# Keys of B transposed once, gate columns inside bq's items, paired products, direct signals and new orders in a hybrid trunk kernel

**Trace summary.** The page is one execution under the profiler, slowest core; times in us unless marked ns, Lnnn a source line. Parts: engine busy times, 40 slices in busy tenths (PEclk is TensorE's granted clock), DMA queues, the critical chain, the costliest instruction groups (busy, mean ns, idle before and its releaser), DMA issues.

```text
span 188.7 us, 3730 instructions; the slowest of 8 cores (185.0 to 188.7 us)
## 1 busy us (share of the span) xinstructions
PE 180.1 (95%) x1180; PEld 122.8 (65%) x1180; DVE 93.9 (50%) x183; ACT 68.1 (36%) x151; POOL 27.9 (15%) x48
## 2 busy tenths in 40 slices
PE   6599999999999999999998999999999999999893
PEld 6478887756687678878575356346844588944561
DVE  0257874868676867485112898835444000123401
ACT  3276760276343246653106526343050214100000
POOL 5100000343523000050001781010000000010000
PEclk9969999999999999999999999999999999999999
DMA  4999999999369970799999699999999999999912
GB/s 95 234 340 321 349 326 339 337 325 340 130 212 280 304 321 0 215 266 274 361 339 346 222 293 280 308 360 347 328 339 333 342 332 347 342 335 333 350 41 56
DMA packets 8259, 53.51 MB, mean 284 GB/s; under 512 B 944, under 2 KB 1200, under 8 KB 2224
## 3 DMA queue, kind: packets, MB, share of 16 engines
q1 hardware_dynamic: 7792, 52.62, 85.6%
q10 hardware_dynamic: 448, 0.66, 1.1%
HBM read 53.01 MB, written 0.26 MB: 282 GB/s over the span
## 4 chain that ended last, share of the span: by engine, by line
PE 92%; DMA 4%; ACT 1%; issue 1%; DVE 0%; ACTq 0%; DVEq 0%
PE PS L1205 12%; PE PS L1156 10%; PE PS L1383 8%; PE PS L1209 6%; PE PS L1211 6%; PE PS L1210 6%; PE PS L1217 5%; PE PS L1278 5%; PE PS L1281 4%; PE PS L1284 4%; PE PS L1161 4%; PE PS L1172 4%; DMA xw_sb<-xw 4%; PE PS L1166 2%; PE PS L1188 2%; PE PS L1365 2%
## 5 line engine op out<-in xcount | busy, mean ns | idle before, releaser
L1205 PE MATMUL PS<-ring,ho 128*64 128x512 f32 x96 | 22.8, 601 | 0.0
L1156 PE MATMUL PS<-ring,ho 128*64 128x256 f32 x160 | 18.5, 382 | 0.0
L1156 PEld LDWEIGHTS PS<-ring,ho 128*64 128x64 f32 x160 | 11.0, 137 | 6.4 <-issue 1.5
L1383 PE MATMUL PS<-WT,home_h 128*128 128x256 f32 x64 | 14.5, 382 | 0.0
L732 ACT ACTIVATE Pr<-PS,st 128x512 f32<-128x512 f32 x12 | 8.2, 686 | 17.1 <-DVE st L1011 11.6
L547 POOL TENSOR_TENSOR st<-st,half_pow 128x4 f32<-128x4 f32 (+2 forms) x11 | 14.0, 1272 | 1.6
L1383 PEld LDWEIGHTS PS<-WT,home_h 128*128 128x128 f32 x64 | 11.9, 190 | 3.1 <-issue 1.6
L1209 PE MATMUL PS<-kv_hi,hT_hi 128*128 128x512 f32 x32 | 13.0, 406 | 0.0
L815 DVE TENSOR_TENSOR kv_lo<-ring,kv_hi 128x512 fp32r<-128x512 f32 x16 | 10.6, 686 | 4.4 <-ACT kv_hi L630 3.8
L1205 PEld LDWEIGHTS PS<-ring,ho 128*64 128x64 f32 x96 | 6.3, 136 | 10.0 <-issue 9.9
L1211 PE MATMUL PS<-kv_hi,hT_lo 128*128 128x512 f32 x32 | 12.7, 396 | 0.0
(11 more groups left out here) (254 smaller groups left out, 330.1 us busy)
## 6 DMA issues: line engine op xcount, KB each, us to landing
ring<-wst SPq DMA_DIRECT2D x40, 1024.0 KB, 13.2
home_h<-wst SPq DMA_DIRECT2D x3, 1024.0 KB, 16.3
ring<-xw SPq DMA_DIRECT2D x2, 1024.0 KB, 15.5
home_kv<-wst SPq DMA_DIRECT2D x2, 1024.0 KB, 18.9
xw_sb<-xw SPq DMA_DIRECT2D x3, 512.0 KB, 9.7
misc_sb<-misc SPq DMA_DIRECT2D x1, 800.0 KB, 19.1
xw_sb<-xw SPq DMA_DIRECT2D x1, 536.0 KB, 6.9
w_sb<-w SPq DMA_DIRECT2D x1, 256.0 KB, 19.2
```

The costliest lines, as they stand in the source:

```text
L1156: ins = pe.matmul(bank[rows_(m), 0:HB], ho[:, k, HALO:QH], w[:, o:o + HB], start=k == 0, stop=k == NK - 1)
L1205: ins = pe.matmul(bank[rows_(n), :], ho[:, k, HALO:QH], w[:, o:o + BW], start=k == 0, stop=k == NK - 1)
L1383: ins = pe.matmul(PS[:, a, i * AH * Q:(i + 1) * AH * Q], x_, WT[:, t, :, :].rearrange("p h q -> p (h q)"), start=t == 0, stop=t == NT - 1)
```

**Timings so far.**

| | before |
|---|---|
| median of 3 executions | 189.0 us (188.81 to 189.68) |
| the profiled execution's own time | 190.22 us |
| its span, slowest core (core 4) | 188.7 us |
| spans of the 8 cores | 185.0 to 188.7 us |
| TensorE / VectorE / ScalarE / GpSimd busy | 95% / 50% / 36% / 15% |
| moved by DMA | 53.51 MB, mean 284 GB/s |

**Task.**

```python
h = rms_norm(x, norm_g)
z = h @ w_in
aq, ak, av, ag, bq, bkv, bbg, bg, cu, cg, mg = split(z)
# A: differential attention, 4 heads x 2 maps of 64
ya = (rms_norm(diff_attention(rms_norm(aq), rms_norm(ak), av, lam), a_subln_g) * 0.2 * silu(ag)) @ w_branch[0]
# B: 8 heads of 64 in 2 groups; compressed, selected (S) and sliding-window (W) keys
qb = rms_norm(bq, b_q_g); gates = sigmoid(bbg)               # bbg: 8 heads x 3
k_cmp = rms_norm(silu(blocks(kv[0,0]) @ phi_w1) @ phi_w2, b_k_g[0])   # 31 compressed keys a group
k_slc, k_win = rms_norm(kv[1,0], b_k_g[1]), rms_norm(kv[2,0], b_k_g[2])
ob = gates[0]*attend(qb, k_cmp) + gates[1]*attend(qb, k_slc) + gates[2]*attend(qb, k_win)
yb = (ob * silu(bg)) @ w_branch[1]
yc = (pool_mixer(cu, c_w, c_scale) * silu(cg)) @ w_branch[2]
out = x + sum(sigmoid(mg[i]) * y for i, y in enumerate((ya, yb, yc))) @ w_out
```

**Change tried.**

- The weights of B's gates (`bbg`, 2 x 12 columns) move from the `misc` load into bq's two items, which become 2048 + 96 wide, get homes of their own outside the ring and are loaded right after `misc`. The products `own bq` are 268 columns wide and the step `bbg` on TensorE falls away.
- B's normalised keys are written once; `ktr sw` has 2 transposes a tile instead of 4. ScalarE and VectorE drain them by group, and GpSimd copies the high part to the upper partitions (`kdup`). Scores of S and W wait for all four copies.
- `rrow` and the compressed scores (`csc`) become pairs on the two 64-column halves; `csc` is float32 instead of a high and a low part, with one more copy of the queries (`QF`) on ScalarE and VectorE.
- `osum` makes the halo row sums of all columns at once; GpSimd raises them to the power, and the steps `odiag` and `orow` on VectorE and TensorE fall away.
- The first load is cut in two, `WARM` is 15 instead of 14, a consumer's semaphore is raised by the producing instruction where it had been raised by an extra one behind it, and the four lists are new.

```diff
-WARM = 14
+WARM = 15
@@ loads
+                if i == 0:
+                    sp.dma_start(xw_sb[:, 0:NHEAD + SEQ], xw_in[:, 0:NHEAD + SEQ]).then_inc(xw_loaded[0], 16)
+                    sp.dma_start(xw_sb[:, NHEAD + SEQ:NHEAD + 2 * SEQ], xw_in[:, NHEAD + SEQ:NHEAD + 2 * SEQ]).then_inc(sw0_loaded, 16)
+                    return
...
             sp.dma_start(misc[:, :], misc_in).then_inc(misc_done, 16)
+            for i, home in enumerate((home_bq0, home_bq1)):
+                sp.dma_start(home[:, :], bq_in[i]).then_inc(bq_in_done[i], 16)
@@ GpSimd
+                elif kind == "kdup":
+                    wait_hi(pool, ("ktr", "sw", a))
+                    pool.tensor_copy(K1[DK:P, :, a * P:(a + 1) * P], K1[0:DK, :, a * P:(a + 1) * P].bitcast(F32)).then_inc(k_doubled, 1)
@@ ScalarE, ktd sw
-                        act.activation(K1[:, :, t * P:(t + 1) * P], tr_bank.rearrange("p (b s) -> p b s", b=4), ACT.Copy).then_inc(tr_hi, 1)
+                        for g in range(G):
+                            ins = act.activation(of_group(K1, 0, g, t), tr_keys(g), ACT.Copy)
+                        ins.then_inc(tr_hi, 1)
@@ VectorE, one of the direct signals
-                    link(ins)
-                    dve.sem_inc(t2_half, 1)
+                    ins.then_inc(t2_half, 1)
@@ TensorE
+                if c == "bq":
+                    for k in range(4 * i, 4 * i + 4):
+                        for m in range(2):
+                            o = ((k % 4) * 2 + m) * (HB + NG)
+                            ins = pe.matmul(bank[rows_(m), 0:HB + NG], ho[:, k, HALO:QH], w[:, o:o + HB + NG], start=k == 0, stop=k == NK - 1)
...
-                elif kind == "bbg":
-                    for k in range(NK):
-                        for g in range(G):
-                            ins = pe.matmul(bank[rows_(g), 0:NG], ho[:, k, HALO:QH], bbg_w[:, k, g * NG:(g + 1) * NG], start=k == 0, stop=k == NK - 1)
...
                     for i in range(2):
-                        ins = pe.matmul(tr_bank[0:QH, 2:4], sqo[:, i, :], ones[:, 0:2], start=i == 0, stop=i == 1)
+                        for m in range(2):
+                            ins = pe.matmul(tr_bank[rows_(m), 2:2 + QH], ones[:, 0:DK], sqo[:, i, :], start=i == 0, stop=i == 1)
...
-                    pe.matmul(tr_bank, ones[:, :], diag.rearrange("p t s -> p (t s)"), start=True, stop=True).then_inc(tr_made, 1)
+                    for m in range(2):
+                        ins = pe.matmul(tr_bank[rows_(m), 0:HB], ones[:, 0:DK], d[:, m * HB:(m + 1) * HB], start=True, stop=True)
...
-                        transposes(step, blocks(kn[:, t * BW:(t + 1) * BW], 4))
+                        transposes(step, blocks(kn[:, t * BW:t * BW + HB], 2))
...
+                        pe.wait_ge(k_doubled, NT)
...
-                        pe.matmul(o, QA[:, i, :], KC1[:, kc], start=True, stop=False)
-                        ins = pe.matmul(o, QB[:, i, :], KC2[:, kc], start=False, stop=True)
+                        for m in range(2):
+                            ins = pe.matmul(PS[rows_(m), B_SC, i * CP:(i + 1) * CP], QF[:, i, rows_(m)], KC[:, kc], start=True, stop=True)
...
-                elif kind == "orow":
-                    for m in range(2):
-                        ins = pe.matmul(tr_bank[rows_(m), 0:QH], ones[0:QH, rows_(m)], odiag, start=True, stop=True)
```

More of the change, by code:

```diff
@@ L21 @@
 ITEM = 2048
+BQ_ITEM = ITEM + 4 * 2 * 12
 PE_ORDER = """
[L25 to L32, removed]
+    kv sw 0, kv sw 1, kv sw 2, kv sw 3, kv sw 4, kv sw 5, kv sw 6, osum, own bq.0, own bq.1, sums, kv sw 7, rrow, own aq.0,
@@ new lines @@
+    qtr bq, cmp 0, cmp 1, ktr sw 0, own ag.0, own ag.1, own aq.1, ktr sw 1, cmp 2, ktr sw 2, cmp 3, ktr sw 3, own bg.0,
+    own cg.0, qtr aq, sc 4, kv ak 0, own bg.1, sc 5, kv ak 1, pt 4, sc 6, kv ak 2, pt 5, own cg.1, gtr bg, sc 7, kv ak 3, pt 6,
+    sc 8, kv ak 4, pt 7, kv ak 5, pv 0, own mg0.0, own ph.0, sc 9, kv ak 6, kv ak 7, pt 8, sc 10, own mg0.1, own mg0.2, pt 9,
+    own mg0.3, own ph.1, sc 11, own ph.2, ktr ak 0, ktr ak 1, own mg1.0, own ph.3, ktr ak 2, pt 10, own mg1.1, ktr ak 3, pt 11,
@@ L33 @@
+    own mg1.2, htr, sc 0, sc 1, phi2, own mg1.3, pv 1, kctr, own cu.0, csc, own mg2.0, own cu.1, sc 2, cpt, sc 3, pt 1,
+    own mg2.1, own mg2.2, ctr, pv 2, own mg2.3, pt 3, gtr cg, px 0, px 1, px 2, px 3, cw, pva, own wb2.0, own wb2.1, own wb1.0,
+    otr, own wb1.1, own wb0.0, own wb0.1, mtr 0, own wb0.2, own wo.0, mtr 1, own wo.1, own wo.2, own wo.3
 """
 ACT_ORDER = """
-    x 0, ssq 0, split sw 1, ssq 1, x 1, x 2, ssq 2, split sw 2, split sw 3, x 3, ssq 3, x 4, x 5, split sw 4, split sw 5, ssq 4,
@@ L41 @@
-    ptd 11, htr, phi2, drain mg1, ex 0, ex 1, kctr, csc, drain cu, cpt, ex 2, ex 3, pxd 0, ctr, pxd 1, drain mg2, gtr cg, pxd 2,
-    pxd 3, oas, otd, xr, mtr 0, mtr 1, out 0, out 1
+    x 0, ssq 0, x 1, split sw 1, x 2, split sw 2, ssq 1, split sw 3, ssq 2, ssq 3, x 3, x 4, split sw 4, split sw 5, ssq 4,
+    ssq 5, x 5, split sw 6, x 6, ssq 6, x 7, split sw 7, sso, ssq 7, drain bbg, qs bq, consts, kd sw 0, rrow, split cmp 0,
+    kd sw 1, split cmp 1, qtd bq, split cmp 2, kd sw 2, kd sw 3, ktd sw 0, split cmp 3, drain ag, qs aq, ktd sw 1, ktd sw 2,
@@ new lines @@
+    split ak 0, ktd sw 3, split ak 1, split ak 2, qtd aq, split ak 3, cmpd 0, ex 4, ex 5, drain bg, split ak 4, ptd 4, ptd 5,
+    ex 6, split ak 5, drain cg, gtr bg, cmpd 1, ex 7, ptd 6, split ak 6, ex 8, split ak 7, ptd 7, ex 9, kd ak 0, kd ak 1, ptd 8,
+    kd ak 2, kd ak 3, ptd 9, ex 10, ex 11, drain mg0, ktd ak 0, ktd ak 1, late, drain ph, ktd ak 2, ptd 10, ktd ak 3, ptd 11,
+    htr, phi2, ex 0, drain mg1, ex 1, kctr, csc, ex 2, ex 3, drain cu, cpt, ctr, drain mg2, pxd 0, pxd 1, pxd 2, gtr cg, pxd 3,
@@ L43 @@
+    oas, otd, xr, mtr 0, mtr 1, out 0, out 1
 """
 DVE_ORDER = """
[L45 to L52, removed]
+    split sw 0, x 0, split sw 1, x 1, x 2, split sw 2, split sw 3, ssum 0, x 3, x 4, split sw 4, split sw 5, ssum 1, x 5,
@@ new lines @@
+    split sw 6, x 6, ownh, sso, ssum 2, split sw 7, osum, consts, x 7, sums, qs bq, rdiag, qn bq, ks sw 0, split cmp 0,
+    split cmp 1, kn sw 0, qtd bq, gates, split cmp 2, ks sw 1, kn sw 1, ks sw 2, split cmp 3, ks sw 3, ktd sw 0, kn sw 2, qs aq,
+    kn sw 3, ktd sw 1, masks, ktd sw 2, qn aq, split ak 0, split ak 1, ktd sw 3, cmpd 0, cmpd 1, mx 4, gate ag, ps 4,
+    split ak 2, mx 5, qtd aq, ps 5, split ak 3, gate bg, mx 6, split ak 4, ps 6, split ak 5, mx 7, gate cg, mx 8, ps 7,
+    split ak 6, split ak 7, xb 0, drain pv0, ps 8, mx 9, ks ak 0, ks ak 1, pool 0, mx 10, ps 9, ks ak 2, kn ak 0, pool 1,
@@ L71, in parse, with hybrid_trunk @@
     return out
-def hybrid_trunk(nc, xw_in, wst, misc_in, w2_in, late_in, xr_in, out):
+def hybrid_trunk(nc, xw_in, wst, bq_in, misc_in, w2_in, late_in, xr_in, out):
     D, SEQ = 1024, 512
@@ L106, in hybrid_trunk @@
     KV_ALL = len(kv_tiles)
-    CHUNK_KINDS = ("own", "bbg", "pv", "pva", "cw")
+    CHUNK_KINDS = ("own", "pv", "pva", "cw")
     chunks = []
@@ L114, in hybrid_trunk @@
                 chunks.append(c)
-    SMALL = [c for c in chunks if c in ("bbg", "pva", "cw") or c[:2] == "pv"]
+    SMALL = [c for c in chunks if c in ("pva", "cw") or c[:2] == "pv"]
     TANHS = [s[1] for s in ACTS if s[0] == "drain" and s[1] in ("ag", "bg", "cg", "ph")]
@@ L122, in dve_drains @@
         for s in DVES:
-            if s[0] == "qn":
+            if s == ("qn", "aq"):
                 yield s[1]
-            elif s[0] == "drain" and s[1] in ("ph", "cw", "pv0", "pv1", "pv2"):
+            elif s[0] == "drain" and s[1] in ("cw", "pv0", "pv1", "pv2"):
                 yield s[1]
@@ L155, in hybrid_trunk @@
     assert all(u_jobs.index(u + 1) == u_jobs.index(u) + 1 for u in (0, 2))
-    hi_jobs = [s for s in tr_jobs if s[0] in ("ktr", "qtr", "kctr")]
+    hi_jobs = [s for s in tr_jobs if s[0] in ("ktr", "qtr")]
     S0, W0 = AH, AH + HPG
@@ L220, in hybrid_trunk @@
         X = sb("X", [P, LP, 2, G * CP], F32)
+        early = ExitStack()
+        sb("end_of_xw", [P, NHEAD], F32, early)
+        home_bq0 = sb("home_bq0", [P, BQ_ITEM], F32, early)
+        early.close()
         WT = sb("WT", [P, NT, AH, Q], F32)
@@ L253, in hybrid_trunk @@
         o_ += 2 * DK
-        kcn2 = T2f[0:G * CP, o_:o_ + 2 * DK]
-        o_ += 2 * DK
+        kcn2 = T2f[0:G * CP, o_:o_ + DK]
+        o_ += DK
         PTc = T2f[:, o_:o_ + 2 * P].rearrange("p (a q) -> p a q", a=2)
@@ L258, in hybrid_trunk @@
         Pc = T2f[:, o_:o_ + P]
-        m_ = [0, NK * QH, NK * QH + NK * 2 * NG, misc_in.shape[1]]
-        xoh, bbg_w, rows = (misc[:, a:b] for a, b in zip(m_, m_[1:]))
-        xoh, bbg_w = xoh.rearrange("p (k t) -> p k t", k=NK), bbg_w.rearrange("p (k n) -> p k n", k=NK)
+        xoh, rows = misc[:, 0:NK * QH].rearrange("p (k t) -> p k t", k=NK), misc[:, NK * QH:]
         inv = w2_sb[:, 2 * NH * DK:].rearrange("p (g t) -> p g t", g=4)
@@ L288, in hybrid_trunk @@
         c_in = sem("c_in")
```

(98 more changed lines are left out.)

164 lines of the change are left out of this document (72 added, 92 removed).

**Forecast.** TensorE was taken to set the end, busy for 180.1 us of 188.7. Work taken off it, 2.5 us together, and 0.6 us at the start gave a forecast of 185.9 us, between 184.1 and 188.3 us.

**After the run.** The edit saved 1.4% of the run time.

| | before | after |
|---|---|---|
| median | 189.12 us (188.81 to 189.68, 5 runs) | 186.76 us (186.12 to 191.66, 5 runs) |
| ratio, 95% interval | | 0.986 (0.985 to 0.988) |
| span of the profiled execution, slowest core | 188.7 us | 184.6 us |
| median span of the 8 cores | 186.3 us | 183.4 us |
| TensorE busy, median of the cores | 178.85 us | 175.93 us |

The kernel is 1.4% faster: 2.4 us by the medians, 2.6 us by the ratio.

The account below looks back on a forecast made before the run.

Parts of the forecast that it names:

- The sum of the pieces: TensorE: work taken off it was to save 2.5 us together and come back nearly in full.
- The gate columns: TensorE: 32 matmul records taking 1.11 us become twelve more columns on bq, costing 0.2 us; about 0.9 us saved.
- The 1/rms row: TensorE: 512 columns taking 1.10 us become two 256-column halves side by side, about 0.5 us; 0.55 us saved.
- The key transposes: TensorE: transposes of B's keys go from four to two a tile, saving 0.9 us.
- The compressed scores and the row sums of the own rows: TensorE: dropped own-row broadcast and grown halo sum nearly cancel, as do the compressed scores; 0.2 us saved, an estimate.
- The start: First key tile: split first load and added warm-up pair shorten the 2.3 us wait; 0.6 us likeliest, up to 2 us.
- The new orders: The engines' orders of work: counted as nothing.
- the strongest way to a slower kernel: TensorE, sliding-window keys to first scores: new orders or waiting for four key copies stall it; 4.5 us gives 190.4 us; slower 0.07.
- Side steps on other engines: Key copies to the upper partitions and one more query copy: they lie on engines with 50% load or less.
- The direct signals: Signals sent directly: counted as nothing.

**Why the prediction was right, and where it was not.**

The kernel went from 189.1 to 186.8 us, a ratio of 0.986 (0.985 to 0.988). The forecast was 185.9 us in a range of 184.1 to 188.3 us, and faster: right in direction and range, 0.9 us too low.

**Main cause.** The change takes 2.85 us of work off TensorE, which is busy for 95% of the span. Shown: with the changed kernel's lists, loads and signals kept and 2.5 us of TensorE's old work put back (separate gate columns, four transposes a key tile, a 512-column 1/rms row, the compressed scores twice), the ratio to before was 1.001 (0.999 to 1.003). On the slowest core the whole gain was gone. In its trace this core also waited 1.7 us for weights near the end, which no other core did; on the middle core the 2.5 us of put-back work took 2.1 of 2.8 us away, and about half of the other 0.7 us is work that wasn't put back (the row sums of the own rows above all).

**The sum of the pieces** was forecast at 2.5 us and is 2.85 us by the traces, start to next start on core 4; TensorE's busy time fell by 2.9 us, from 178.85 to 175.93 us (medians of the cores). The gate columns cost 0.96 us and cost 0.10 us now as twelve more columns of bq (3.52 to 3.62 us), a saving of 0.86 us where 0.9 us was forecast. The 1/rms row went from 1.03 to 0.48 us, as forecast. The key transposes saved 0.7 us where 0.9 us was forecast: half the records took more than half of the time (1.67 us for 16 transposes, 0.97 us for 8). The compressed scores and the row sums of the own rows had been counted as 0.2 us together, as nearly cancelling; they saved 0.48 and 0.26 us. So one term was too large by 0.2 us and one too small by 0.5 us.

**New waits** had no term in the sum. On every core two waits of 0.6 us went, and one of 1.1 to 1.2 us and one of 0.6 us came, about 0.5 us more; 2.85 us of work less this is close to the 2.4 to 2.6 us by which the time fell.

That two products with 64-column operands run side by side is what two of the pieces rest on, the 1/rms row and the compressed scores, and the traces show it: four records of 256 columns on the two halves hold the engine for 0.48 us, two of 512 columns on the whole array for 1.03 us. The Trainium skill, page "TensorE: Matmul & The Clock Gate", section "Part 3: Packing small matmuls — row/col tiling", says that where the operands fill only a part of the array, several matmuls can run in it at the same time on different tiles; the trace agrees.

**The start** was the step that failed. The forecast took 0.6 us, and up to 2 us, from a first load cut in two and a longer warm-up, because the slowest core of one traced execution began late and ran its first matmuls at a granted clock of 0.60. With the old start put back the ratio was 0.986 (0.984 to 0.989), the same as with the new one within about 0.6 us, and the first key matmul still began at 6.0 to 7.6 us. In a version of the kernel before with less work on TensorE and the old start it began at 6.2 to 7.9 us. The trace had shown one execution, and one of 190.22 us where the others took 188.81 to 189.68 us. Without this term the same sum gives 189.0 - 2.5 = 186.5 us, within 0.3 us of what was measured; that this is so close is in part luck, as the work saved was 0.35 us more than forecast and the new waits took about as much.

**The new orders** were counted as nothing. As a gain on their own that nearly holds: new lists with the old work gave 1.001 on the slowest core, and at most some 0.35 us of gain beyond the work on the middle one. But the saved work needs them. With the old lists, the changed kernel had TensorE busy for only 176.8 us and still took 1.003 (1.001 to 1.005) of the time before: 2.6 us of idle time between 13 and 60 us stood in the place of the work. Two waits on core 7 show the ways. TensorE came early to a projection whose weights had not landed (1.4 us), while the loads moved 299 to 356 GB/s. And the bank of A's queries was drained late (1.5 us), because a key copy of 0.81 us stood ahead of their power on GpSimd, and that power took 1.86 us where others of its size took 1.0 us, for a reason that no run shows. Two moves in the old lists that treat these two waits brought back 1.1 us (0.4 to 1.8) of the 3.1 us; the rest is not assigned. The forecast had named stalls between the sliding-window keys and the first scores as the strongest way to a slower kernel, but had them come from the new orders or from the wait for the key copies; they came with the old ones, and the new lists kept them away. The kernel before with 2.3 us of work merely left out became 1.5 us faster (0.9 to 2.0) under its old lists, so the whole gain was lost only together with the new steps, homes and signals; no run separates these.

**Side steps on other engines** were forecast to cost nothing. Under the new lists no wait of TensorE behind its start is put down to GpSimd, though GpSimd's busy time rose from 27.9 to 44.5 us; under the old lists a key copy was part of a wait of 1.5 us. The direct signals weren't tried alone; with the old work under the new lists, they, the new start and the lists together came to 0.1% on the slowest core, with an interval of 0.2% to either side.

**What is left on the table.** TensorE now waits 1.1 to 1.2 us on every core for WT, the attention weights of A in transposed form. With 2.5 us of work put back ahead of A's last scores the wait was still 1.1 to 1.2 us, so it belongs to the chain from these scores to WT and not to the work ahead of it. No run tried to shorten it.

**What to carry to other kernels.**

Where one engine is busy for 95% of the span, work taken off it can be summed piece by piece, start to next start, and came back almost in full here (2.4 to 2.6 of 2.85 us); but only if the order of the work and the arrival of the data can follow, so after such a cut look for new waits at the first place that is reached early, and re-order there. Ask of a delay that one profiled execution shows at its start whether a second execution shows it too, before counting its removal as a gain: here three of eight cores started their first key product at 8.7 to 9.0 us in one execution, and in the traces of two other kernels with the same start none did so later than 7.9 us. A step that is cheap on an idle engine still belongs behind whatever that engine does for the critical one.

**What the runs showed of the hardware.**

Raising 128x80 values to a power on GpSimd took 13.3 us, in one instruction:

```profile
58.13 13.34 POOL L590 TENSOR_TENSOR U<-U,half_pow 128x80 f32<-128x80 f32 x1 [0.21 <-POOL K L621]
```

That is 0.17 us for each value of a partition. The same operation took 1.0 us on 128x4 in most places (1.86 us in one), and 1.9 us on 128x8 (mean of four), about 0.2 us a value, so it grows with the size almost from the first. The copy of 64x512 values on the same engine took 0.6 to 0.9 us. The long power isn't seen to hold up TensorE, as its result is first used at 98.5 us, 27 us after its end. An addition of 128x496 float32 values on the same engine took 1.3 us, 2.6 ns a value. The Trainium skill, page "GPSIMD Engine Reference", section "3.1 Elementwise — side-by-side cycle accounting", gives 4497 ns for an addition of 2048 float32 values, which makes 2.2 ns a value, an estimate from that figure; the trace is near it. A power cost some 60 times what the addition cost in the same trace, so a price for one must be read from a trace of its own.
